# Row numbers of the experts' slots formed by one-hot matmuls on chip, and sigmoids moved from VectorE to ScalarE

### What does this kernel compute?

```python
expert = grp[:, None] * EXPERTS_PER_GROUP + top_idx        # 512 tokens x 2 choices, 32 experts
...
    def expert_block(args):
        tok, wt, e = args
        xb = h_pad[tok]
        y = (jax.nn.silu(xb @ w_gate[e]) * (xb @ w_up[e])) @ w_down[e]
        return y * wt[:, None]
...
    h = rms_norm_2(x, pre_w)
    proj = h @ w_in
    o_sb = merge_heads(stick_breaking_attention(q_sb, k_sb, v_sb)) * jax.nn.silu(sb_gate)
    gdn_qkv = jax.nn.silu(causal_depthwise_conv(gdn_qkv, conv_w))
    ...
    o_g = merge_heads(rms_norm_2(o_g, gdn_norm_w)).astype(x.dtype) * jax.nn.silu(gdn_gate)
    merged = (jax.nn.sigmoid(merge_sb) * (o_sb @ w_branch_sb)
              + jax.nn.sigmoid(merge_gdn) * (o_g @ w_branch_gdn))
    y = merged @ w_out
    return x + rms_norm_2(y, post_w)
```

### Which lines change?

The row numbers of the first 64 slots no longer pass through HBM. VectorE writes, for each choice k and each tile of 128 tokens, a one-hot matrix "picked" (token by slot, 1 where the token's rank is the slot) and "coded" (token by expert, the token's row number where the expert was chosen). Eight matmuls of picked with coded add up to the read and write row numbers of all 32 experts, and one VectorE operation adds an offset and writes them as integers. The HBM table is still written, after the first two gathers and scatters, and is read only if there is an overflow. Apart from that, the sigmoids of the fills, the experts and the last eight gates become exp, ln(1 + x), exp on ScalarE, and VectorE's adds and reciprocals of them go. The diff, cut to its core:

```diff
     r[:, 3, 0] = (np.arange(P) // CAP).astype(np.int32).view(f)
+    r[:, 3, 1] = NO_TOKEN + np.arange(P) // CAP
+    for q in range(NT):
+        r[:, 1, 8 + q] = 2 * (q * P + np.arange(P)) - NO_TOKEN
+        for k in range(2):
+            r[:, 1, 16 + k * NT + q] = 2 * (2 * (q * P + np.arange(P)) + k) - NO_TOKEN
+    r[:, 4:8, :] = (np.arange(P) % CAP).reshape(4, NEXP)
...
+        picked = rv(1424, 2, NT * P).rearrange("p k (q n) -> p k q n", q=NT)
+        coded = [rv(256, NT, 2 * NEXP), at(20480, NT, 2 * NEXP)]
...
+            nc.gpsimd.memset(tabs[:, 1, NEXP:2 * NEXP], NO_TOKEN).then_inc(sem("cleared"), 1)
+            pool.wait_ge(sem("cleared"), CLEARED["stage"] + 1)
             pool.wait_ge(sem("vector_step"), VECTOR_STEP["row_numbers"] + 1)
...
                 scatter(u)
+            pool.wait_ge(sem("vector_step"), VECTOR_STEP["slots"] + 1)
+            for n in range(2 * NT):
+                pool.indirect_dma_start(out=table, out_offset=bass.IndirectOffsetOnAxis(ap=slot[:, n:n + 1].bitcast(U32), axis=0),
+                                        in_=val[:, n:n + 1].bitcast(U32), in_offset=None,
+                                        bounds_check=ROUNDS * CAP * NEXP - 1, oob_is_err=False).then_inc(sem("table_set"), 16)
...
+            pool.wait_ge(sem("vector_step"), VECTOR_STEP["flag"] + 1)
+            pool.wait_ge(sem("table_set"), 32 * NT)
             more = pool.value_load(flag[0:1, 0:1], min_val=0, max_val=1)
             with pool.If(more > 0):
+                for n in range(2):
+                    pool.dma_start(tabs[64 * n:64 * n + 64, 0, :].bitcast(U32), table.rearrange("(p n) o -> p (n o)", p=CAP)).then_inc(sem("table_in"), 16)
+                pool.wait_ge(sem("more_rows"), 4)
...
+            def expert_gate(n):
+
+                nc.scalar.activation(ge[:, 0, :], bank(2, 256), ACT.Exp, scale=-1.0).then_inc(sem("gate_steps"), 1)
+                act.wait_ge(sem("gate_steps"), 2 * n + 1)
+                nc.scalar.activation(ge[:, 1, :], ge[:, 0, :], ACT.Ln, bias=ONES[:, 0:1]).then_inc(sem("gate_steps"), 1)
+                act.wait_ge(sem("gate_steps"), 2 * n + 2)
+                nc.scalar.activation(ge[:, 2, :], ge[:, 1, :], ACT.Exp, scale=-1.0).then_inc(sem("gate_exp"), 1)
+
             for name in ("ye", "more_ye", "more_done"):
                 act.sem_inc(sem(name), 1)
             with act.Fori(0, NEXP // 2) as i:
                 for u in range(2):
                     act.wait_ge(sem("blocks_used"), 6 * i + (B_MOE + 3 * u + 1))
-                    nc.scalar.activation(ge[:, 0, :], bank(2, 256), ACT.Exp, scale=-1.0).then_inc(sem("gate_exp"), 1)
+                    expert_gate(2 * i + u)
...
                     act.wait_ge(sem("silu_done"), f - 1)
-                nc.scalar.activation(cv[:, f % 2, :], src, ACT.Exp, scale=-1.0).then_inc(sem("silu_exp"), 1)
+                x_ = cv[:, f % 2, :]
+                act_link(act, nc.scalar.activation(x_, src, ACT.Exp, scale=-1.0))
+                act_link(act, nc.scalar.activation(x_, x_, ACT.Ln, bias=ONES[:, 0:1]))
+                nc.scalar.activation(x_, x_, ACT.Exp, scale=-1.0).then_inc(sem("silu_exp"), 1)
...
-                if n >= 2:
-                    act.wait_ge(sem("merge_out"), n - 1)
-                nc.scalar.activation(sig[:, n % 2, 0, :], bank(2 * (f % 4)), ACT.Exp, scale=-1.0).then_inc(sem("merge_exp"), 1)
+                if n >= KD + 2:
+                    act.wait_ge(sem("merged"), n - KD - 1)
+                s0, s1 = sig[:, n % 2, 0, :], sig[:, n % 2, 1, :]
+                act_link(act, nc.scalar.activation(s0, bank(2 * (f % 4)), ACT.Exp, scale=-1.0))
+                act_link(act, nc.scalar.activation(s0, s0, ACT.Ln, bias=ONES[:, 0:1]))
+                nc.scalar.activation(s1, s0, ACT.Exp, scale=-1.0).then_inc(sem("merge_exp"), 1)
...
-            pe.wait_ge(sem("vector_step"), VECTOR_STEP["slots"] + 1)
+            for k in range(2):
+                pe.wait_ge(sem("vector_step"), VECTOR_STEP["selected"] + k + 1)
+                for q in range(NT):
+                    mm = pe.matmul(bank(5, 2 * NEXP), picked[:, k, q, :], coded[k][:, q, :],
+                                   start=k == 0 and q == 0, stop=k == 1 and q == NT - 1)
+            mm.then_inc(sem("tensor_step"), 1)
...
+            for k, O in enumerate((O1, O2)):
+                for w, numbers in enumerate((rcon[:, 1, 8:8 + NT], rcon[:, 1, 16 + k * NT:16 + (k + 1) * NT])):
+                    link(tt(coded[k][:, :, NEXP * w:NEXP * (w + 1)], O, over(numbers, NEXP), ALU.mult))
             dve.wait_ge(sem("tensor_step"), TENSOR_STEP["ranks_mm"] + 1)
-            link(nc.vector.tensor_copy(Rk, bank(0, P).rearrange("p (q e) -> p q e", q=NT)))
+            ranks = bank(0, P).rearrange("p (q e) -> p q e", q=NT)
+            slot_no = rcon[:, 4:8, :].rearrange("p a b -> p (a b)").unsqueeze(1).to_broadcast([P, NT, P])
             for k, O in enumerate((O1, O2)):
-                link(tt(tmpR, Rk, O, ALU.mult))
+                link(tt(tmpR, ranks, O, ALU.mult))
                 link(nc.vector.tensor_reduce(rk[:, k, :], tmpR, AX.X, ALU.add))
+                tt(picked[:, k, :, :], slot_no, over(rk[:, k, :], P), ALU.is_equal).then_inc(sem("vector_step"), 1)
+            for k, O in enumerate((O1, O2)):
                 link(tt(tmpR, exp_no, O, ALU.mult))
                 link(nc.vector.tensor_reduce(ek[:, k, :], tmpR, AX.X, ALU.add))
+            dve.wait_ge(sem("tensor_step"), TENSOR_STEP["slots_mm"] + 1)
+            dve.wait_ge(sem("cleared"), CLEARED["stage"] + 1)
+            nc.vector.tensor_scalar(tabs[:, 1:3, 0:NEXP], bank(5, 2 * NEXP).rearrange("p (w e) -> p w e", w=2),
+                                    rcon[:, 3, 1:2], None, ALU.add).then_inc(sem("vector_step"), 1)
             link(nc.vector.tensor_copy(rki, rk.rearrange("p a b -> p (a b)")))
...
-            dve.wait_ge(sem("table_in"), 32)
-            half = rcon[:, 3, 0:1].bitcast(I32).to_broadcast([P, ROUNDS * NEXP])
-            link(nc.vector.tensor_scalar(tabs[:, 1, :], tabs[:, 0, :], -2, None, ALU.bitwise_and))
-            link(tt(tabs[:, 1, :], tabs[:, 1, :], half, ALU.bitwise_or))
-            link(nc.vector.tensor_scalar(tabs[:, 2, :], tabs[:, 0, :], 1, None, ALU.logical_shift_left))
-            tt(tabs[:, 2, :], tabs[:, 2, :], half, ALU.bitwise_or).then_inc(sem("vector_step"), 1)
...
             def hidden(u, chain):
 
-                nc.vector.tensor_scalar(ge[:, 1, :], ge[:, 0, :], 1.0, None, ALU.add).then_inc(sem("silu_steps"), 1)
+                nc.vector.tensor_tensor(ge[:, 3, :], ge[:, 2, :], bank(2, 256), ALU.mult).then_inc(sem("silu_steps"), 1)
                 dve.wait_ge(sem("silu_steps"), chain + 1)
-                nc.vector.reciprocal(ge[:, 2, :], ge[:, 1, :]).then_inc(sem("silu_steps"), 1)
-                dve.wait_ge(sem("silu_steps"), chain + 2)
-                nc.vector.tensor_tensor(ge[:, 3, :], ge[:, 2, :], bank(2, 256), ALU.mult).then_inc(sem("silu_steps"), 1)
-                dve.wait_ge(sem("silu_steps"), chain + 3)
...
                 x_ = cv[:, f % 2, :]
-                link(nc.vector.tensor_scalar(x_, x_, 1.0, None, ALU.add))
-                link(nc.vector.reciprocal(x_, x_))
...
-                s0, s1 = sig[:, n % 2, 0, :], sig[:, n % 2, 1, :]
-                link(nc.vector.tensor_scalar(s1, s0, 1.0, None, ALU.add))
-                link(nc.vector.reciprocal(s1, s1))
+                s1 = sig[:, n % 2, 1, :]
```

More of the change, by code:

```diff
@@ L50 @@
 RING2 = 4
-CLEARED = {"cs": 1, "qscale": 3, "qz": 5, "fill": 6, "xg": 9, "stage": 10, "qs": 12, "state": 15}
+CLEARED = {"cs": 1, "qscale": 3, "qz": 5, "fill": 6, "xg": 9, "stage": 10, "qs": 13, "state": 16}
 BROADCAST = {"lambda": 1, "gt1": 3, "ffn": 11, "rbias": 12, "postb": 13}
@@ L65 @@
 SMALL_EXP = from_where(c_exp=1, lambda_exp=1, router_exp=2, alog_exp=1, dt_ln=1, beta_exp=1, egc=1)
-TENSOR_STEP = from_where(mod_turned=1, wcs_mm=1, logits=1, ranks_mm=1, stage_turned=1, ab_mm=1, rows_turned=1)
-VECTOR_STEP = from_where(modr_zero=1, silu_c=1, gains=2, wcs=2, normed=NT + NC, lambda_sums=2, chosen=1, slots=1, flag=1, row_numbers=1, prew=1, rows_zero=1, dt_abs=1, to_last=1)
+TENSOR_STEP = from_where(mod_turned=1, wcs_mm=1, logits=1, ranks_mm=1, slots_mm=1, stage_turned=1, ab_mm=1, rows_turned=1)
+VECTOR_STEP = from_where(modr_zero=1, silu_c=1, gains=2, wcs=2, normed=NT + NC, lambda_sums=2, chosen=1, selected=2, row_numbers=1, slots=1, flag=1, prew=1, rows_zero=1, dt_abs=1, to_last=1)
 NORMS = [("final", 0), ("final", 1), ("second", 0), ("final", 2), ("second", 1), ("final", 3), ("second", 2), ("second", 3)]
@@ L838, in _ @@
                     act.wait_ge(sem("more_gate"), n + 1)
-                    nc.scalar.activation(ge[:, 0, :], bank(2, 256), ACT.Exp, scale=-1.0).then_inc(sem("gate_exp"), 1)
+                    expert_gate(n + NEXP)
             for kind, q in NORMS:
@@ L1822, in _ @@
                     dve.wait_ge(sem("gate_exp"), 2 * i + (u + 1))
-                    hidden(u, 6 * i + 3 * u)
```

(12 more changed lines are left out.)

### What did one profiled run look like?

How to read it: one execution, slowest core, us unless ns; L and a number is a source line. 1 busy time by engine, 2 the same in 40 slices (tenths; PEclk the granted TensorE clock), 3 DMA queues, 4 the chain that set the end, 5 groups by cost and what they waited for, 6 DMA issues and landing times.

```text
span 1631.9 us, 16374 instructions
## 1 busy us (share of the span) xinstructions
PE 1398.3 (86%) x6423; PEld 777.6 (48%) x6423; DVE 613.2 (38%) x913; ACT 263.6 (16%) x553; POOL 169.6 (10%) x269
## 2 busy tenths in 40 slices
PE   2999999898097878878878749999999899999998
PEld 0545456645054444444434324454445376874443
DVE  1200227623333323323322260257777356332831
ACT  2110015502000000000000041132323412211001
POOL 0000000020311111111111110010101031200000
PEclk9999999999599999999999969999999999999999
DMA  8756120012089999999999661121011101003100
GB/s 353 309 244 238 72 103 0 1 52 112 24 361 426 426 427 425 427 426 426 426 427 426 258 263 52 58 86 54 10 52 52 52 1 52 1 1 109 46 13 39
DMA packets 31062, 298.99 MB, mean 183 GB/s; under 512 B 8846, under 2 KB 9542, under 8 KB 13223
## 3 DMA queue, kind: packets, MB, share of 16 engines
q1 hardware_dynamic: 19296, 274.74, 40.8%
q0 software_dynamic: 6368, 12.81, 2.1%
q10 hardware_dynamic: 5350, 10.81, 1.8%
HBM read 294.58 MB, written 13.18 MB: 189 GB/s over the span
## 4 chain that ended last, share of the span: by engine, by line
PE 63%; DMA 20%; DVE 10%; ACT 4%; issue 2%; POOL 1%; SPq 0%; POOLq 0%; DVEq 0%; ACTq 0%
DMA ring<-in_w_up 18%; PE ps L1222 10%; PE ps L1295 10%; PE ps L1200 4%; PE ps L1559 3%; PE ps L1300 3%; PE ps L1110 3%; PE ps L1076 3%; PE ps L1394 3%; PE ps L1054 2%; DVE arena L1888 2%; PE ps L1132 2%; PE ps L1531 1%; PE ps L1345 1%; PE ps L1390 1%
## 5 line engine op out<-in xcount | busy, mean ns | idle before, releaser
L1222 PE MATMUL ps<-ring,arena 128*64 128x256 f32 x2048 | 254.0, 411 | 60.9 <-DMA ring<-in_w_up 60.0
L1222 PEld LDWEIGHTS ps<-ring,arena 128*64 128x64 f32 x2048 | 164.4, 149 | 162.9 <-issue 107.0
L1295 PE MATMUL ps<-arena,ring 128*128 128x512 f32 x512 | 222.9, 592 | 1.6 <-ACT arena L862 1.6
L1295 PEld LDWEIGHTS ps<-arena,ring 128*128 128x128 f32 x512 | 97.2, 190 | 124.2 <-issue 122.2
L1234 PE MATMUL ps<-ring,arena 128*64 128x512 f32 x512 | 116.9, 597 | 25.3 <-issue 25.3
L834 ACT ACTIVATE arena<-ps 128x256 f32<-128x256 f32 x32 | 12.3, 385 | 490.5 <-PE ps L1222 490.5
L1798 DVE TENSOR_SCALAR arena<-arena 128x256 f32<-128x256 f32 x32 | 9.5, 297 | 193.4 <-ACT arena L834 193.4
L1234 PEld LDWEIGHTS ps<-ring,arena 128*64 128x64 f32 x512 | 40.4, 136 | 81.2 <-issue 81.2
L597 POOL DMA_INDIRECT experts_results<-arena x34 | 34.4, 1011 | 383.4 <-DVE arena L1813 382.8
L1813 DVE TENSOR_TENSOR arena<-ps,arena 128x512 f32<-128x512 f32 x32 | 22.1, 691 | 122.9 <-PE ps L1234 122.9
L1888 DVE RECIPROCAL arena<-arena 128x512 f32<-128x512 f32 x20 | 67.1, 3353 | 0.7
(11 more groups left out here) (349 smaller groups left out, 1817.4 us busy)
## 6 DMA issues: line engine op xcount, KB each, us to landing
ring<-in_w_gate SPq DMA_DIRECT2D x32, 2048.0 KB, 20.9
ring<-in_w_up SPq DMA_DIRECT2D x32, 2048.0 KB, 22.5
ring<-in_w_down SPq DMA_DIRECT2D x32, 2048.0 KB, 22.3
ring<-in_w_in SPq DMA_DIRECT2D x16, 2048.0 KB, 8.0
ring<-in_w_ada SPq DMA_DIRECT2D x12, 2048.0 KB, 15.7
ring<-in_w_out SPq DMA_DIRECT2D x4, 2048.0 KB, 8.2
arena<-experts_results POOLq DMA_DIRECT2D x4, 1024.0 KB, 8.1
arena<-in_x ACTq DMA_DIRECT2D x2, 1024.0 KB, 23.1
```

The lines of the kernel that those rows point to most:

```text
L1222: mm = pe.matmul(ps[64 * c:64 * c + 64, b, 0:256], xeT[:, u, k % 4, 64 * (k // 4):64 * (k // 4) + 64], w[:, k, 256 * c:256 * c + 256], sta ...
L1295: mm = pe.matmul(bank(b), w[:, k, c * P:(c + 1) * P], h3T[:, k, :], start=k == 0, stop=k == KD - 1)
```

### How long did it take before?

| | us |
|---|---|
| time before, median of 3 runs | 1634.21 (1633.24 to 1636.06) |
| the profiled execution's own time | 1633.67 |
| its span | 1631.9 |
| PE busy in the span | 1398.3 (86%) |
| DVE busy | 613.2 (38%) |
| ACT busy | 263.6 (16%) |

### Did it help?

Run time went down by 1.6%.

The changed kernel takes 1607.77 us (median of 4 runs, 1605.1 to 1611.38) against 1633.72 us for the kernel before on the same chip: 0.9839 of its time, with a 95% interval of 0.9827 to 0.9852, so 26 us faster. The profiled execution took 1607.44 us, with a span of 1605.7 us.

The account below looks back on a forecast made before the run. Bound before the expert loop by TensorE waiting 28.76 us for gathered rows, in the loop by the weight stream (98% DMA share). 20.5 + 3 + 1 = 24.5 us off 1634.2 gives about 1609.7; predicted 1610 us, range 1605 to 1615.

Parts of the forecast that it names:

- Its main claim: Row numbers' way through HBM is on the path before the expert loop; an earlier start moves the weight-bound loop's end equally.
- The start, 20.5 us less: Before the expert loop, ranks' arrival to first row-number copy on GpSimd: about 4.5 us in place of 25.03, all on the path.
- the tail after the one-hot matrices: Within the start's 4.5 us: the last four small matmuls, about 1.3 us, and one conversion.
- The table scatters ride along for free: Eight scatters (1.28 us each) behind the first gathers take some 10 us GpSimd can spare before the third expert's rows.
- The loop is not shortened by faster gates: Inside the expert loop the faster gate gains nothing, because DMA sets the pace.
- The fills, 3 us less: Second block: of TensorE's 5.2 and 3.7 us waits, between 1100 and 1210 us and at the delta-rule turn, 3 us saved.
- The wait that was counted there instead: TensorE's 3.7 us wait at the turn to the delta rule, counted with one of 5.2 us toward 3 us saved.
- The last gates, 1 us less: Before the output projection, 1 us of TensorE's 2.6 us wait saved; last branch matmuls end about 1 us before the reciprocal.
- The rival, ScalarE's extra activations ahead of the attention's exps: Second block: 20 x 1.3 us = 26 us reach TensorE, nothing saved there, time about 1640 us; chance of slower 0.02.

### Why was the prediction right in its total and wrong in three of its terms?

The prediction gave 1610 us (1605 to 1615), and the time is 1607.77. Its main claim held: the way of the row numbers through HBM stood on the path that sets the end, and an expert loop bound by its weights moves as a whole when it starts earlier. That is the main cause of the outcome. The first expert's rows reach TensorE at 426.24 us in place of 445.59, and with the row numbers alone changed, every sigmoid left on VectorE, the kernel took 1622.36 us, 11.9 less than before. With no table written at all the loop started 18.2 us earlier and ended 19.1 us earlier, and the kernel took 1600.77 us, 33.5 less than before. That the rest of the sum came out right is luck: its errors went against each other.

- **The start, 20.5 us less: nearly right, 19.3 measured.** From the ranks to the first copy of row numbers 5.74 us pass in place of 25.03; 4.5 were forecast. The term that was too small is the tail after the one-hot matrices, put at 1.3 us for the last four small matmuls: from the end of the second one-hot write (419.34) to the conversion (421.92) 2.6 us pass, the last 1.41 of which VectorE waits for the eight matmuls, which take 3.68 us together. The granted clock was 0.50 from 418 to 422 us, TensorE's lower level of 1.2 GHz. It had been there since 405 us: TensorE was busy 2.6 of the 5 us before that, and waited 7.1 us ahead of the ranks. From 430 to 440 us, with TensorE busy 9.2 us of 10, it was 0.94. The Trainium skill ("TensorE: Matmul & The Clock Gate", What's actually happening) says that the throttled clock is the default state and that activity releases it; these rows agree.
- **The table scatters ride along for free: wrong, they cost the loop about 5 us.** The prediction asked only whether GpSimd had 10 us to spare. Before, the scatters ran while the DMA engines were almost idle (share 0.11); now they run when the weight stream starts. From 440 to 450 us the stream moves 196 GB/s in place of 421 at a DMA share of 0.99, and the loop takes 492.6 us, where it took 487.6 before and takes 486.8 with no table written. With memsets in place of the scatters GpSimd's next gather was issued even later, but the stream ran at 421 GB/s and the kernel took 1599.66 us. With the scatters put behind the third gather the wait for that gather was gone, but the stream was slow and the kernel took 1609.86 us. So it is mainly their transfers and not GpSimd's time. While the stream is slow the third gather takes 13.5 us to land in place of 3.2, and TensorE waits 4.6 us for it. How the transfers do it stays open. GpSimd's packets took 2.1% of the DMA engines' time from 440 to 450 us, while a weight packet took 1.17 us in place of 0.55, so it is not that the small packets fill the engines. The Trainium skill ("DMA: Bandwidth & Descriptors", Queues, rings and completion order) has each DMA engine take turns between the queues that it has work for, packet by packet. The trace has packets of both queues in these 10 us (132 of the weights, 133 of GpSimd's), but taking turns with packets of so little recorded time does not by itself give a stream of half the rate.
- **The loop is not shortened by faster gates: right.** With the sigmoids of the experts and of the last gates alone on ScalarE the loop took 487.3 us in place of 487.6.
- **The fills, 3 us less: mis-sized, about 10 to 14.** With the fills' sigmoids alone moved, the kernel took 1623.91 us, 10.4 less; in the changed kernel their two stages gave 13.8. Two things were missed. The first is the clock. In the stretch of the fills TensorE idled 3.3 us less, which is about what was forecast, but its matmuls also took 3.8 us less, with a granted clock of 1.00 in place of 0.98. Before, the clock was 0.52 from 1205 to 1210 us, behind three waits of 1.7, 0.9 and 0.8 us. These waits named GpSimd, which itself had waited for VectorE: the fills' reciprocals were 24.5% of the chain of work that ended last from 1100 to 1210 us, and are gone from it with the fills alone moved. The second is the turn to the delta rule, the attention branch that starts when the last fill is through. A wait of 3.0 us there stood in the list of waits, put down to "issue", and the prediction did not count it. It was a wait for the last fill's reciprocal (3.35 us) and product on VectorE, and the eight matmuls behind it took 5.31 us where they take 3.60 without it. The wait that was counted there instead, 3.7 us for ScalarE, did not change at all. In the changed kernel this turn gave 6.6 us, with the fills alone 4.9.
- **The last gates, 1 us less: right.** The stage ahead of the output projection took 87.59 us in place of 88.57, both in the change and with those gates (and the experts' sigmoids) alone.
- **The rival, ScalarE's extra activations ahead of the attention's exps: did not happen.** With the fills alone moved ScalarE was busy 70.1 us of the 152.9 of their stretch, up from 50.1 of 160.0, and no wait of TensorE for it grew.
- **A loss that the sum did not have, 2.9 us:** in the profiled execution of the changed kernel the first 128 projection matmuls took 58.03 us, not 55.17, at a granted clock of 0.50 and then 0.61 at their start, after the same 21 us wait as before. Three of the eight profiled executions of this case show such a start (57.95 to 58.21 us) and five do not, among them two with the same early start of the loop. It is more likely a matter of the execution than of the change, but with one profile of each kernel that is not shown.

Put together: 19.3 - 5.0 - 2.9 + 7.2 + 6.6 + 1.0 = 26.2 us, where 20.5 + 3 + 1 = 24.5 had been forecast.

### What carries over to other kernels?

Work taken off the critical path still has to be placed: before moving small DMAs behind the critical ones, look at what the DMA engines do at that time, not only at the queue that issues them, and if their result is needed only in a rare branch, issue them there (here 7 us). A wait put down to "issue" can be one for another engine, as the 3.05 us here: look up in the timeline which instruction ended just before the waiting one began. The engine that a wait names may have waited itself, as GpSimd did here for VectorE: follow the chain back one step more. And where an engine off the path is relieved, count beside the waits that it ends also the slow matmuls right behind them, as these were about half of what the fills gave.

### What did the runs show of the hardware that was not expected?

- Eight scatters of 128 four-byte words each, 4 KB in all, cost a weight stream about 2.5 MB: 196 GB/s for 10 us in place of 421, at a DMA share of 0.99 against 1.00. The small packets took 2.1% of the engines' time, but each weight packet 1.17 us in place of 0.55. Issued 2.7 us later, the scatters cost more (76, 260 and then 332 GB/s, the loop 9.5 us longer).
- A gather of one expert's rows lands in 2.7 to 3.2 us with nothing beside it, in 8.3 to 9.5 us beside the full stream, and in 13.5 us behind the table scatters.
- A reciprocal of 128x512 on VectorE takes 3.35 us, and an exp, a ln or a second exp of that size on ScalarE 0.60 to 0.72 us, so a sigmoid of three activations comes out sooner than one of an activation, an add (0.42 us) and the reciprocal.
